# Softmax weights of every second attention job scaled by a product with a diagonal

## The chip, the cores and the metric

The kernel runs on one core of one Trainium2 chip. The metric is the device time of one execution in microseconds. Three executions of the kernel before took 646.78 to 647.22, median 647.11.

## The reference

Two transformer layers over 256 rows of 1024 columns, in float32. The first layer's mixer is an NSA attention (compressed, selected and window branch, gated per head), the second's is a MoBA attention, which at this length is plain causal attention; each mixer is followed by a layer norm, a SwiGLU network and another layer norm. Cut to what the change touches:

```
# NSA, per head, for the selected and the window branch
s = (q @ k.T) * scale                 # masked: key position <= row
p = softmax(s)
o = g0 * o_cmp + g1 * (p_sel @ v_sel) + g2 * (p_win @ v_win)
# MoBA, per head
p = softmax((q @ k.T) * scale)        # same mask
o = p @ v
```

## The kernel before, in words

The weights of all layers come as 1 MB units (`stream`) through SyncE's queue into `raw`. For each unit ACT rounds it to `w_hi` (L458) and DVE makes the rest `w_lo` (L736); PE multiplies rows by weights with three products per tile (L1102 to L1104). That is most of PE's work.

The change lies in the attention stages, which the function `attend` of each engine writes out. There is one for NSA (16 jobs; job i is a pair of heads, even i for the selected branch and odd i for the window branch) and one for MoBA (8 jobs, numbers 16 to 23 over all, each a pair of heads). A job is a pair of heads h = 0, 1 by 256 rows in two halves of 128. Half 0 has 128 keys, half 1 has 256. For job i:

- PE, `scores` (L1293, masks L1299): q by k into banks of `ps`, with head h on partitions 64h to 64h + 63, after the exponentials of job i - 2 (`p_ready`).
- DVE, `row_maxima` (L910): two reductions.
- ACT, `exp` (L588): four exponentials into `probs` in the arena, which give the row sums too. `probs` has two buffers, taken by i % 2.
- DVE, `scale_probs` (L918, then L926 in NSA or L929 in MoBA): the reciprocal of the sums, then four multiplications of `probs` in place by it (and by the gate of the head in NSA). Signals `p_scaled`.
- PE, `turn_probs` (L1313): twelve transpositions of 64 partitions x 128 columns, six blocks by two parts, into `pT_ps`; part 0 and part 1 lie on partitions 0 to 63 and 64 to 127 and go to different banks. It waits for `p_scaled` and for the copy of the job before.
- ACT: copies `pT_ps` to `probsT` (L458), signals `pT_ready`.
- PE, `weigh_values` (L1324 in even NSA jobs, L1327, L1330): v by probsT. ACT and DVE then split the output into `a_hi` and `a_lo`.

PE's order of pieces is fixed by the loop of its `attend`: scores of job i + 2, turning of job i, weighing of job i - 1. In the last two jobs of a stage a half unit of the output weights takes the place of the scores. DVE's order is row maxima of i + 2, scaling of i + 1, `a_lo` of i - 2. ACT's is `a_hi` of i - 2, copy of i, exponentials of i + 2. The engines are tied by semaphores alone. In DVE's code `link` makes an instruction wait for the one before it.

The line of the turning, with the part's rows `of`:

```
last = nc.tensor.transpose(pT_ps[:, n, part, :], probs[of, b, at:at + P], ident[of, of])
```

GpSimd makes the constants (identities, masks) at the start and signals `consts` at the end of that list.

Of the kernel before, what the change touches and what calls it, by code (L numbers as in the profile page):

```python
# [23 lines left out]
HD = 64  # L24
NH = 16
KV = 4
HALF = 2
P = 128
# [31 lines left out]
def build(nc, x_rows, x_cols, stream, w_gates, w1, w2, cpos, positions, norms, out):  # L60
# [4 lines left out]
    ALU = mybir.AluOpType  # L65
# [3 lines left out]
    with ExitStack() as ctx:  # L69
        def sb(name, shape, dt=f32):  # L70
            return ctx.enter_context(nc.sbuf_tensor(name, shape, dt))
# [16 lines left out]
        arena = sb("arena", [P, 8192])  # L88

        values = arena[:, 0:2048].rearrange("p (h n) -> p h n", h=HALF)
        probs = arena[:, 3072:4608].rearrange("p (b n) -> p b n", b=2)
        probsT = arena[:, 4608:6144].rearrange("p (b n) -> p b n", b=2)
        silu = arena[:, 6144:6656].rearrange("p (h n) -> p h n", h=HALF)
# [27 lines left out]
        gates = sb("gates", [P, HALF, NH, 3])  # L123
        neg_max = sb("neg_max", [P, JOBS, HALF, 2])
        sums = sb("sums", [P, JOBS, HALF, 2])
        coef = sb("coef", [P, JOBS, HALF, 2])
# [8 lines left out]
        ident = sb("ident", [P, P])  # L135
        ident_b = sb("ident_b", [P, P], bf16)
        causal = sb("causal", [P, 2, P], bf16)
        ident_o = sb("ident_o", [P, P], bf16)
        cmp_mask = sb("cmp_mask", [P, HALF, 16])
        row_ok = sb("row_ok", [P, HALF])  # L140
        own_head = sb("own_head", [P, 8])
# [62 lines left out]
        p_scaled = sem("p_scaled")  # L204
# [77 lines left out]
        pT_ps = ps[:, 4:6, 0:384].rearrange("p q (n r) -> p n q r", r=HD)  # L282
# [9 lines left out]
        set_ps = ps[:, 4:6, :].rearrange("p b (t r) -> p (b t) r", r=S)  # L292
        hT_ps = ps[:, 2, :].rearrange("p (h t r) -> p h t r", h=HALF, t=2)

        def s_bank(b, h):

            return 2 * (1 - b) + h
# [58 lines left out]
        def _(gp):  # L356
            steps = [0]

            def link(ins):

                steps[0] += 1
                ins.then_inc(g_step, 1)
                gp.wait_ge(g_step, steps[0])
# [16 lines left out]
            nc.gpsimd.memset(hid_rows[:, :], 0.0)  # L380
            nc.gpsimd.memset(ident_b[:, :], 0.0)
            nc.gpsimd.memset(ident_o[:, :], 0.0)
            link(nc.gpsimd.memset(ident[:, :], 0.0))
            for m in (ident, ident_b):
                nc.gpsimd.affine_select(out=m[:, :], in_=m[:, :], compare_op=ALU.not_equal, fill=1.0, base=0,
                                        pattern=[[-1, P]], channel_multiplier=1)

            nc.gpsimd.affine_select(out=causal[:, :, :], in_=causal[:, :, :], compare_op=ALU.is_ge, fill=NEG,
                                    base=0, pattern=[[0, 2], [-1, P]], channel_multiplier=1)

            link(nc.gpsimd.affine_select(out=ident_o[:, :], in_=ident_o[:, :], compare_op=ALU.not_equal, fill=1.0,
                                         base=-HD, pattern=[[-1, P]], channel_multiplier=1))
            nc.gpsimd.affine_select(out=ident_o[:, :], in_=ident_o[:, :], compare_op=ALU.not_equal, fill=1.0,
                                    base=HD, pattern=[[-1, P]], channel_multiplier=1)

            nc.gpsimd.affine_select(out=cmp_mask[:, :, :], in_=cmp_mask[:, :, :], compare_op=ALU.is_ge, fill=NEG,
                                    base=1 - CB, pattern=[[P, HALF], [-CS, 16]], channel_multiplier=1)

            nc.gpsimd.affine_select(out=row_ok[:, :], in_=row_ok[:, :], compare_op=ALU.is_ge, fill=0.0,
                                    base=1 - CB, pattern=[[P, HALF]], channel_multiplier=1)  # L400

            link(nc.gpsimd.affine_select(out=both_parts[:, :], in_=both_parts[:, :], compare_op=ALU.not_equal, fill=1.0,
                                         base=0, pattern=[[-1, 48]], channel_multiplier=1))
            link(nc.gpsimd.affine_select(out=both_parts[:, :], in_=both_parts[:, :], compare_op=ALU.not_equal, fill=1.0,
                                         base=-48, pattern=[[-1, 48]], channel_multiplier=1))
            link(nc.gpsimd.affine_select(out=own_head[:, :], in_=own_head[:, :], compare_op=ALU.is_ge, fill=0.0,
                                         base=0, pattern=[[-16, 8]], channel_multiplier=1))
            nc.gpsimd.affine_select(out=own_head[:, :], in_=own_head[:, :], compare_op=ALU.is_ge, fill=0.0,
                                    base=15, pattern=[[16, 8]], channel_multiplier=-1)
# [3 lines left out]
                                         base=-HD, pattern=[[0, 2], [-1, P]], channel_multiplier=1))  # L413
            link(nc.gpsimd.memset(causal_o[0:HD, :, :], 0.0))
            nc.gpsimd.affine_select(out=causal_o[0:HD, :, :], in_=causal_o[0:HD, :, :], compare_op=ALU.is_ge, fill=NEG,
                                    base=HD, pattern=[[0, 2], [-1, P]], channel_multiplier=1).then_inc(consts, 1)
# [303 lines left out]
        def _(dve):  # L720
# [3 lines left out]
            def link(ins):  # L724

                steps[0] += 1
                ins.then_inc(v_step, 1)
                dve.wait_ge(v_step, steps[0])
# [115 lines left out]
            for kv in range(2):  # L844
                for q in range(2):
                    src = set_ps[HD * q:HD * (q + 1), 2 * kv:2 * kv + 2, :].rearrange("p b (n j) -> p j b n", j=CS)
                    for part in range(2):
                        lo = HD * part
                        last = nc.vector.tensor_tensor(
                            blocks[lo:lo + HD, kv, :, q:KV:2, :], src[:, :, :, part:part + NCMP],  # L850
                            cpos_sb[lo:lo + HD, kv, :].unsqueeze(2).unsqueeze(3).to_broadcast([HD, CS, 2, NCMP]), ALU.add)
# [11 lines left out]
            for m in range(2):  # L863
                last = nc.vector.tensor_copy(
                    hid_rep[:, m, :, :].rearrange("p b (g r n) -> p (b g) r n", g=2, r=4),
                    hidT[:, m, 1, :, :].unsqueeze(2).to_broadcast([P, KV, 4, 16]))
# [8 lines left out]
            for hb in range(2):  # L875
                last = nc.vector.tensor_tensor(
                    vcz[:, hb, :, :], ps[:, 1, 64 * (hb + 1):64 * (hb + 2)].unsqueeze(1).to_broadcast([P, 8, HD]),
                    own_head[:, :].unsqueeze(2).to_broadcast([P, 8, HD]), ALU.mult)
# [25 lines left out]
            def attend(jobs, job, j0, a0, u):  # L904
                def row_maxima(i):
                    b = i % 2
                    dve.wait_ge(s_ready, j0 + i + 1)
                    for half in range(HALF):
                        keys = P * (half + 1)
                        last = nc.vector.tensor_reduce(  # L910
                            neg_max[:, j0 + i, half, :],
                            ps[:, s_bank(b, 0):s_bank(b, 1) + 1, P * half:P * half + keys], AX.X, ALU.max, negate=True)
                    last.then_inc(max_ready, 1)

                def scale_probs(i):

                    dve.wait_ge(p_ready, j0 + i + 1)
                    link(nc.vector.reciprocal(coef[:, j0 + i, :, :], sums[:, j0 + i, :, :]))  # L918
                    for half in range(HALF):
                        keys = P * (half + 1)  # L920
                        for h in range(2):
                            at = slice(2 * P * half + h * keys, 2 * P * half + (h + 1) * keys)
                            one_over_sum = coef[:, j0 + i, half, h:h + 1]
                            if j0 == 0:
                                gate = gates[:, half, i // 2 * 2 + h, 1 + i % 2:2 + i % 2]
                                last = nc.vector.tensor_scalar(probs[:, i % 2, at], probs[:, i % 2, at],  # L926
                                                               one_over_sum, gate, ALU.mult, ALU.mult)
                            else:
                                last = nc.vector.tensor_scalar(probs[:, i % 2, at], probs[:, i % 2, at],  # L929
                                                               one_over_sum, None, ALU.mult)  # L930
                    last.then_inc(p_scaled, 1)

                def outputs_lo(i):
                    t = job(i)[0]
                    dve.wait_ge(a_hi_ready, a0 + t + 1)
                    minus(a_lo[:, :, t, :], out_ps(t), a_hi[:, :, t, :].bitcast(f32)).then_inc(a_lo_ready, 1)

                row_maxima(0)
                if j0 == 0:
                    rest_to(u + 2)  # L940
                row_maxima(1)
                scale_probs(0)
                if j0 > 0:
                    scale_probs(1)
                rest_to(u + 2)
                for i in range(jobs):
                    if i + 2 < jobs:
                        row_maxima(i + 2)
                    if (j0 == 0 or i > 0) and i + 1 < jobs:
                        scale_probs(i + 1)  # L950
                    if i >= 2 and job(i - 2)[4]:
                        outputs_lo(i - 2)
                    if i >= jobs - 2:
                        rest_to(u + 3 + i - (jobs - 2))
                for i in range(jobs - 2, jobs):
                    if job(i)[4]:
                        outputs_lo(i)
# [141 lines left out]
        def _(pe):  # L1099
# [203 lines left out]
            def turn_probs(i_all):  # L1303
                b = i_all % 2
                pe.wait_ge(p_scaled, i_all + 1)
                if i_all > 0:
                    pe.wait_ge(pT_ready, i_all)
                blocks_of = [256 * half + h * P * (half + 1) for h in range(2) for half in range(HALF)]
                blocks_of += [256 + h * S + P for h in range(2)]
                for n, at in enumerate(blocks_of):  # L1310
                    for part in range(2):
                        of = slice(HD * part, HD * (part + 1))
                        last = nc.tensor.transpose(pT_ps[:, n, part, :], probs[of, b, at:at + P], ident[of, of])  # L1313
                last.then_inc(pT_done, 1)

            def weigh_values(job, j0, i, a0):
# [254 lines left out]
```

## Time and profile before

| | |
|---|---|
| median of 3 executions | 647.11 us |
| profiled execution | 646.68 us |
| its span in the trace | 644.9 us |
| PE busy in the span | 630.9 us, 98% |
| DVE busy | 398.6 us, 62% |
| ACT busy | 310.3 us, 48% |
| NSA attention stage | about 82 to 130 us in the span |
| MoBA attention stage | about 409 to 433 us in the span |

The span runs from the first to the last instruction that the profiler recorded; the execution's time is 1.8 us longer. PE's clock was granted at full speed in all slices but the first and last of the page's row (0.997 over the span). Busy times of matmuls are those of the records, which overlap: each lasts longer than the step from its start to the next one's. Steps below are therefore taken from start to start.

### The profile page before, as it was taken

To read this page: it belongs to the slowest core of one execution; us is meant where nothing else is said; L and a number is where in the kernel's file an instruction comes from. 1 tells how busy PE (TensorE), PEld (TensorE's weight loads), DVE (VectorE), ACT (ScalarE), POOL (GpSimd) and SP (SyncE) were. 2 spreads that over 40 slices of the span, in tenths; PEclk is the share of its full clock that TensorE was granted. 3 is DMA by queue.
4 is the path that set the end of the run, shared out by engine and by line. 5 is a ranking of instruction groups with operands and counts; after the bars stand their busy time and mean duration, and the time that the engine had idled before them with its cause. 6 is when DMAs were issued, how large, how long until landed. Compare 5 with 4: busy or idle time off the path is not lost.

```text
span 644.9 us, 8838 instructions
## 1 busy us (share of the span) xinstructions
PE 630.9 (98%) x3435; PEld 506.4 (79%) x3435; DVE 398.6 (62%) x507; ACT 310.3 (48%) x437; POOL 22.6 (4%) x68
## 2 busy tenths in 40 slices
PE   8999999999999999999999999999999999999995
PEld 6777766688888888888877888768888888888884
DVE  5885688867664445545577755777674454555436
ACT  6573589834544443333453454784454333344420
POOL 4000000001000000000000000000100000000002
PEclk9999999999999999999999999999999999999998
DMA  8993420036565555455533653323567445555301
GB/s 308 396 359 137 150 113 2 22 114 241 211 261 196 195 183 178 175 186 189 195 131 135 257 196 130 131 82 116 196 264 249 176 176 186 190 192 195 131 0 65
DMA packets 18720, 113.05 MB, mean 175 GB/s; under 512 B 2817, under 2 KB 3329, under 8 KB 6017
## 3 DMA queue, kind: packets, MB, share of 16 engines
q1 hardware_dynamic: 16528, 102.65, 43.6%
q10 hardware_dynamic: 1008, 5.77, 2.3%
q0 software_dynamic: 1152, 4.19, 2.0%
q8 instruction: 22, 0.36, 0.2%
q14 instruction: 10, 0.07, 0.0%
HBM read 111.56 MB, written 1.05 MB: 175 GB/s over the span
## 4 chain that ended last, share of the span: by engine, by line
PE 87%; DVE 7%; ACT 3%; DMA 1%; issue 1%; SPq 1%; DVEq 0%; ACTq 0%
PE ps L1102 25%; PE ps L1104 25%; PE ps L1103 25%; PE ps L1293 2%; PE ps L1393 2%; ACT arena L588 2%; DMA raw<-stream 1%; DVE arena L926 1%; DVE neg_max L910 1%; PE ps L1184 1%; PE ps L1233 1%; DVE w_lo L736 1%; PE ps L1327 1%; ACT w_hi L458 1%; PE ps L1313 1%
## 5 line engine op out<-in xcount | busy, mean ns | idle before, releaser
L736 DVE TENSOR_TENSOR w_lo<-raw,w_hi 128x2048 fp32r<-128x2048 f32 (+2 forms) x101 | 220.2, 2185 | 103.9 <-ACT w_hi L458 103.3
L458 ACT ACTIVATE w_hi<-raw 128x2048 fp32r<-128x2048 f32 (+2 forms) x101 | 184.8, 1834 | 103.0 <-PE ps L1104 91.1
L1102 PE MATMUL ps<-w_hi,a_hi 128*128 128x512 f32 x580 | 230.5, 397 | 1.6 <-DVE w_lo L736 1.1
L1104 PE MATMUL ps<-w_hi,a_lo 128*128 128x512 f32 x580 | 226.3, 390 | 0.0
L1103 PE MATMUL ps<-w_lo,a_hi 128*128 128x512 f32 x580 | 226.0, 390 | 0.0
L1102 PEld LDWEIGHTS ps<-w_hi,a_hi 128*128 128x128 f32 x580 | 108.9, 188 | 26.8 <-DVE w_lo L736 3.6
L1104 PEld LDWEIGHTS ps<-w_hi,a_lo 128*128 128x128 f32 x580 | 108.9, 188 | 23.3
L1103 PEld LDWEIGHTS ps<-w_lo,a_hi 128*128 128x128 f32 x580 | 109.1, 188 | 21.2
L1102 PE MATMUL ps<-w_hi,h_hi 128*128 128x512 f32 x160 | 62.4, 390 | 0.0
L1104 PE MATMUL ps<-w_hi,h_lo 128*128 128x512 f32 x160 | 62.3, 390 | 0.0
L1103 PE MATMUL ps<-w_lo,h_hi 128*128 128x512 f32 x160 | 62.3, 389 | 0.0
L636 ACT ACTIVATE arena<-ps 128x512 f32<-128x512 f32 x18 | 10.8, 598 | 68.4 <-PE ps L1104 68.4
L458 ACT ACTIVATE h_hi<-ps 128x512 fp32r<-128x512 f32 x20 | 12.0, 599 | 60.2 <-PE ps L1393 60.2
L588 ACT ACTIVATE arena<-ps,neg_max 128x128 f32<-128x128 f32 (+1 forms) x96 | 39.6, 453 | 0.9 <-DVE neg_max L910 0.9
L1037 DVE TENSOR_TENSOR arena<-arena,ps 128x512 f32<-128x512 f32 x18 | 12.4, 687 | 37.9 <-ACT arena L636 37.9
L1104 PEld LDWEIGHTS ps<-w_hi,h_lo 128*128 128x128 f32 x160 | 30.1, 188 | 6.3
L1103 PEld LDWEIGHTS ps<-w_lo,h_hi 128*128 128x128 f32 x160 | 30.0, 188 | 6.2
L1102 PEld LDWEIGHTS ps<-w_hi,h_hi 128*128 128x128 f32 x160 | 30.0, 188 | 6.1
L458 ACT ACTIVATE arena<-ps 128x768 f32<-128x768 f32 (+2 forms) x29 | 24.0, 832 | 18.0 <-PE ps L1104 11.8
L736 DVE TENSOR_TENSOR h_lo<-ps,h_hi 128x512 fp32r<-128x512 f32 x20 | 13.8, 690 | 28.5 <-ACT h_hi L458 28.5
L910 DVE TENSOR_REDUCE neg_max<-ps 128x2 f32<-128x256 f32 (+1 forms) x48 | 24.3, 550 | 7.4 <-PE ps L1299 7.4
L431 POOL TENSOR_TENSOR rstd<-var_eps,minus_half 128x1 f32<-128x1 f32 x8 | 7.9, 993 | 490.5 <-DVE var_eps L984 490.5
(165 smaller groups left out, 484.5 us busy)
## 6 DMA issues: line engine op xcount, KB each, us to landing
raw<-stream SPq DMA_DIRECT2D x94, 1024.0 KB, 4.8
arena<-w ACTq DMA_DIRECT2D x4, 1024.0 KB, 13.8
rows<-norms POOLq DMA_DIRECT2D x8, 512.0 KB, 4.7
x_cols_raw<-x_cols SPq DMA_DIRECT2D x4, 256.0 KB, 6.0
raw<-stream SPq DMA_DIRECT2D x2, 512.0 KB, 7.1
x<-x_rows ACTq DMA_DIRECT2D x1, 1024.0 KB, 4.8
out<-x SPq DMA_DIRECT2D x3, 256.0 KB, 2.0
raw<-stream ACTq DMA_DIRECT2D x2, 256.0 KB, 4.5
```

Source lines behind the costliest of these rows:

```text
L431: nc.gpsimd.tensor_tensor(rstd[:, l, half:half + 1], var_eps[:, l, half:half + 1], minus_half[:, :], ALU.pow).then_inc(rstd_ready, 1)
L458: return nc.scalar.activation(dst, src, ACT.Copy, scale=scale)
L588: last = nc.scalar.activation(probs[:, b, at:at + keys], ps[:, s_bank(b, h), P * half:P * half + keys], ACT.Exp, bias=neg_max[:, j0 + i, h ...
L636: nc.scalar.activation(silu[:, :, :], ps[:, 0:2, 0:FC], ACT.Silu).then_inc(silu_ready, 1)
L736: return nc.vector.tensor_tensor(dst, a, b, ALU.subtract)
L910: last = nc.vector.tensor_reduce(neg_max[:, j0 + i, half, :], ps[:, s_bank(b, 0):s_bank(b, 1) + 1, P * half:P * half + keys], AX.X, ALU.ma ...
L1037: nc.vector.tensor_tensor(h_rows[:, :, :], silu[:, :, :], ps[:, 0:2, FC:2 * FC], ALU.mult).then_inc(h_ready, 1)
L1102: nc.tensor.matmul(dst, hi, m_hi, start=start, stop=False)
L1103: nc.tensor.matmul(dst, hi, m_lo, start=False, stop=False)
L1104: return nc.tensor.matmul(dst, lo, m_hi, start=False, stop=stop)
L1293: nc.tensor.matmul(ps[:, s_bank(b, h), P * half:P * half + keys], qT[on, q, P * half:P * (half + 1)], kk[on, k, 0:keys], start=half == 0, ...
L1393: last = nc.tensor.transpose(hT_ps[:, half, t, :], h_rows[:, half, P * t:P * (t + 1)], ident[:, :])
```

## The change

In jobs with odd i, `scale_probs` no longer multiplies `probs`. It multiplies the reciprocals by the gates (in NSA) and then a half identity `ident_h` (row r has its one at column r mod 64) by the four factors of each row. That makes `coef_diag`, 128 x 4 x 64: for each head and half a diagonal of the factors in each of the two parts. `turn_probs` then multiplies `probs` by the diagonal (`matmul`, stationary `probs`, moving `coef_diag`) where it transposed. Even jobs stay as they are. `coef_diag` has one buffer, in arena columns 2048 to 2303, which hold nothing else in these stages.

```
+        coef_diag = arena[:, 2048:2304].rearrange("p (n c) -> p n c", n=4)
...
+        ident_h = sb("ident_h", [P, HD])
...
+        def scaled_while_turned(i):
+
+            return i % 2 == 1
...
+            nc.gpsimd.memset(ident_h[:, :], 0.0)
...
+            nc.gpsimd.affine_select(out=ident_h[:, :], in_=ident_h[:, :], compare_op=ALU.not_equal, fill=1.0,
+                                    base=0, pattern=[[-1, HD]], channel_multiplier=1)
...
+            nc.gpsimd.affine_select(out=ident_h[:, :], in_=ident_h[:, :], compare_op=ALU.not_equal, fill=1.0,
+                                    base=-HD, pattern=[[-1, HD]], channel_multiplier=1)
...
                     dve.wait_ge(p_ready, j0 + i + 1)
                     link(nc.vector.reciprocal(coef[:, j0 + i, :, :], sums[:, j0 + i, :, :]))
+                    if scaled_while_turned(i):
+                        if j0 == 0:
+                            link(nc.vector.tensor_tensor(coef[:, i, :, :], coef[:, i, :, :],
+                                                         gates[:, :, i // 2 * 2:i // 2 * 2 + 2, 1 + i % 2], ALU.mult))
+                        nc.vector.tensor_tensor(
+                            coef_diag, ident_h[:, :].unsqueeze(1).to_broadcast([P, 4, HD]),
+                            coef[:, j0 + i, :, :].rearrange("p h n -> p (h n)").unsqueeze(2).to_broadcast([P, 4, HD]),
+                            ALU.mult).then_inc(p_scaled, 1)
+                        return
...
+                coef_of = [2 * half + h for h in range(2) for half in range(HALF)] + [2, 3]
                 for n, at in enumerate(blocks_of):
                     for part in range(2):
                         of = slice(HD * part, HD * (part + 1))
-                        last = nc.tensor.transpose(pT_ps[:, n, part, :], probs[of, b, at:at + P], ident[of, of])
+                        if scaled_while_turned(i_all):
+                            last = nc.tensor.matmul(pT_ps[:, n, part, :], probs[of, b, at:at + P],
+                                                    coef_diag[of, coef_of[n], :], start=True, stop=True)
+                        else:
+                            last = nc.tensor.transpose(pT_ps[:, n, part, :], probs[of, b, at:at + P], ident[of, of])
                 last.then_inc(pT_done, 1)
```

On DVE, in the NSA stage, scaling of job 1, row maxima of job 4 and scaling of job 3 follow one another. `arena` is where `probs` and `coef_diag` lie. Before:

```order
L918 RECIPROCAL coef<-sums 128x4 [waits p_ready]
L926 TENSOR_SCALAR arena<-arena,coef,gates 128x128 [waits v_step]
L926 TENSOR_SCALAR arena<-arena,coef,gates 128x128
L926 TENSOR_SCALAR arena<-arena,coef,gates 128x256 x2
L910 TENSOR_REDUCE neg_max<-ps 128x2 [waits s_ready]
L910 TENSOR_REDUCE neg_max<-ps 128x2
```

With the change, at the same place:

```order
L929 RECIPROCAL coef<-sums 128x4 [waits p_ready]
L932 TENSOR_TENSOR coef<-coef,gates 128x4 [waits v_step]
L934 TENSOR_TENSOR arena<-ident_h,coef 128x256 [waits v_step]
L921 TENSOR_REDUCE neg_max<-ps 128x2 [waits s_ready]
L921 TENSOR_REDUCE neg_max<-ps 128x2
```

Four multiplications have made room for two, and nothing else on DVE has changed its place. On PE, in the NSA stage, scores of job 5, turning of job 3 and weighing of job 2 follow one another. Before:

```order
L1293 MATMUL ps<-kk,qT 128x128 [waits p_ready]
L1293 MATMUL ps<-kk,qT 128x128
L1293 MATMUL ps<-kk,qT 128x256 x2
L1299 MATMUL ps<-causal,ident_b 128x2x128 x2
L1299 MATMUL ps<-warm_in,ident_o 128x2x128 x2
L1313 MATMUL ps<-ident,arena 128x64 [waits pT_ready,p_scaled]
L1313 MATMUL ps<-ident,arena 128x64 x11
L1324 MATMUL ps<-arena,blocks_mem 128x256 [waits pT_ready]
```

With the change:

```order
L1319 MATMUL ps<-warm_in,ident_o 128x2x128 x2
L1335 MATMUL ps<-arena 128x64 [waits pT_ready,p_scaled]
L1335 MATMUL ps<-arena 128x64 x11
L1349 MATMUL ps<-arena,blocks_mem 128x256 [waits pT_ready]
```

The place and the waits are the same; the kind of the twelve is another.

## Rows read from the trace of the kernel before

**Rows 1.** The page, busy time and share of the span, TensorE.

```profile
PE 630.9 (98%) x3435; PEld 506.4 (79%) x3435; DVE 398.6 (62%) x507; ACT 310.3 (48%) x437; POOL 22.6 (4%) x68
```

**Rows 2.** The chain that ended last, NSA stage: start us, us, engine, line.

```profile
94.54 1.02 DVE neg_max L910 x2
...
95.68 1.26 DVE arena L926 x4
```

**Rows 3.** Timeline of PE, NSA stage: start us, us, engine, line, operation, count.

```profile
91.41 0.59 PE L1313 MATMUL ps<-ident,arena 64*128 64x64 f32 x12 [0.24 <-DVE arena L926]
91.92 0.70 PE L1324 MATMUL ps<-arena,blocks_mem 128*128 128x256 f32 x2
...
93.35 0.93 PE L1293 MATMUL ps<-kk,qT 64*128 64x128 f32 x8
...
94.33 0.54 PE L1313 MATMUL ps<-ident,arena 64*128 64x64 f32 x12
94.80 0.65 PE L1327 MATMUL ps<-arena 128*64 128x256 f32 x4
...
95.60 0.93 PE L1293 MATMUL ps<-kk,qT 64*128 64x128 f32 x8
...
96.98 0.59 PE L1313 MATMUL ps<-ident,arena 64*128 64x64 f32 x12 [0.24 <-DVE arena L926]
```

**Rows 4.** Timeline of DVE, NSA stage, same columns.

```profile
95.48 0.17 DVE L918 RECIPROCAL coef<-sums 128x4 f32<-128x4 f32 x1
95.68 1.24 DVE L926 TENSOR_SCALAR arena<-arena,coef,gates 128x128 f32<-128x128 f32 x4
```

**Rows 5.** Timeline of ACT, NSA stage.

```profile
94.91 0.81 ACT L458 ACTIVATE arena<-ps 128x768 f32<-128x768 f32 x1 [0.46 <-PE ps L1313]
```

**Rows 6.** Timeline of ACT, MoBA stage.

```profile
418.13 0.92 ACT L458 ACTIVATE arena<-ps 128x768 f32<-128x768 f32 x1
...
420.67 0.97 ACT L458 ACTIVATE arena<-ps 128x768 f32<-128x768 f32 x1
```

**Rows 7.** Timeline of PE, MoBA stage.

```profile
412.72 0.39 PE L1330 MATMUL ps<-arena 128*64 128x128 f32 x4
413.24 0.93 PE L1293 MATMUL ps<-kk,qT 64*128 64x128 f32 x8
...
415.82 0.93 PE L1293 MATMUL ps<-kk,qT 64*128 64x128 f32 x8
...
416.81 0.59 PE L1313 MATMUL ps<-ident,arena 64*128 64x64 f32 x12
...
420.71 0.93 PE L1293 MATMUL ps<-kk,qT 64*128 64x128 f32 x8
...
421.97 0.58 PE L1313 MATMUL ps<-ident,arena 64*128 64x64 f32 x12
```

**Rows 8.** Groups of instructions by form: busy us, mean ns of one, idle before.

```profile
L766 DVE TENSOR_TENSOR turn<-rows,cos 128x256 f32<-128x256 f32 x7 | 3.0, 422 | 6.2 <-ACT rows L458 6.2
```

**Rows 9.** The same view, the turnings of all 24 jobs.

```profile
L1313 PE MATMUL ps<-ident,arena 64*128 64x64 f32 x288 | 13.7, 228 | 2.9 <-DVE arena L926 2.5
```

**Rows 10.** Timelines of PE and its weight loads (PEld), at 59 and 93 us.

```profile
59.18 1.06 PE L1256 MATMUL ps<-w2v_sb,arena 128*128 128x64 f32 x8
...
59.13 0.97 PEld L1256 LDWEIGHTS ps<-w2v_sb,arena 128*128 128x128 f32 x8
...
93.35 0.52 PEld L1293 LDWEIGHTS ps<-kk,qT 64*128 64x128 f32 x8 [0.17 <-issue]
...
94.22 0.50 PEld L1313 LDWEIGHTS ps<-ident,arena 64*128 64x128 f32 x12
```

**Rows 11.** Timeline of PE, turning of NSA job 1.

```profile
85.83 0.59 PE L1313 MATMUL ps<-ident,arena 64*128 64x64 f32 x12 [1.05 <-DVE arena L926]
```

**Rows 12.** Timelines of POOL (end of its list of constants) and DVE (first user).

```profile
8.79 0.40 POOL L415 TENSOR_SCALAR_AFFINE_SELECT warm_in<-warm_in 64x256 bf16<-64x256 bf16 x1
...
18.80 0.16 DVE L813 CAST pos_f<-pos_i 128x2 f32<-128x2 int32 x1
```

## The prediction

> **What bounds the kernel now.** I read the page first: PE is busy 98% of the span [rows 1]. So an instruction added to PE costs its whole length wherever PE has no waiting in front of it, and time saved elsewhere is worth only the waits of PE that it removes. The question is therefore how much PE waits in the attention stages, and for whom.
>
> The chain of the NSA stage [rows 2] repeats every 5.57 us, a pair of jobs: row maxima of an even job on DVE, then the scaling of the odd job before it (L926), then PE's turning, weighing and scoring. DVE's scaling of an odd job is on the path. PE's own rows [rows 3] give the pieces, start to start: turning an odd job 0.51 (91.41 to 91.92), weighing an even one 1.43, scoring 0.98, turning an even job 0.47, weighing an odd one 0.80, scoring 0.98. Together 5.17. The next odd turning would start at 96.58; it starts at 96.98. PE therefore waits 0.40 per pair, all of it ahead of the odd turning. DVE's rows [rows 4] say for whom: reciprocal at 95.48, four scalings from 95.68 that last 1.24, to 96.92. Ahead of even turnings PE waits for nothing (93.35 + 0.98 = 94.33). ACT is behind PE here: it idled 0.46 before its copy of an even job's turned weights [rows 5].
>
> In the MOBA stage ACT sets the pace: its copies of two successive jobs lie 2.54 apart with nothing idle between [rows 6], 5.08 a pair. PE has room there: 0.28 ahead of the turning of job 5 (420.71 to 421.97 is 1.26, where the same piece takes 0.99 at 415.82) [rows 7]; the same 1.26 stands before the turnings of jobs 2 and 4; and 0.20 before the scores at 413.24, which come 0.52 after the last weighing where 0.32 is usual.
>
> **The change part by part.**
>
> *Removed on DVE:* in each odd job four scalings, from recip to the start of the turning 1.50 us in NSA (95.48 to 96.98). *Added:* one product with the gates of 128x4, which I take like the step from reciprocal to scaling, 0.20 [rows 4], and one diagonal of 128x256 with broadcast inputs, 0.42 by the like operation at L766 [rows 8]. New way: 0.20 + 0.20 + 0.42 + 0.06 for the signal = 0.88, so 0.62 earlier. A MOBA job has no gate product; it saves about as much, and its waits of 0.28 are covered. Since the wait is 0.40 in NSA, that much is the most it can give per pair there; the rest makes DVE idle.
>
> *Added on PE:* twelve turnings of an odd job become true f32 products. Neither stationary nor moving width changes (128 and 64 columns, 64 partitions), so what counts is how a true f32 product is carried out. A transposition is one weight load and one product: 288 in the trace for 24 jobs of 12 [rows 9]. The f32 products of L1256 are 4 in the code and 8 in the trace, each with its own load. So 12 pairs of instructions become 24. Their pace comes from [rows 10]. For L1256, 64 moving columns as here, 8 products take 1.06 with the last 0.275 long: (1.06 - 0.275)/7 = 0.112 apart, and so are their loads: (0.97 - 0.19)/7 = 0.11. That is for all 128 partitions. With 64 partitions the two halves of the array work at once: the 8 loads of the scores (L1293) come in 0.52, which is four couples 0.11 apart, and the 12 loads of a turning in 0.50, six couples 0.07 apart; by its products (0.54 long, last one 0.22) 0.063 apart. So a turning is 6 couples at 0.063 = 0.38 now, and 12 couples at 0.11 = 1.32 after the change: **0.94 more** for each odd job. The bounds: at the pace of transpositions 24 pairs would take 12 x 0.063 = 0.76, 0.38 more; with no overlap of the halves 24 x 0.112 = 2.69, 2.31 more. I take 0.94, since L1293 has the same operands' shape (64 partitions, 128 columns loaded, true f32).
>
> The terms above stand without a page. The Trainium skill, "TensorE: Matmul & The Clock Gate", section Terms, calls transpose mode four times faster for FP32, and so speaks against this change: by it the turning would grow from 0.38 to 1.52, 1.14 more. My rows give a factor of 3.5. It is a rival below.
>
> *PE in NSA, eight odd jobs.* Job 1: PE idled 1.05 before its turning [rows 11], so all of the 0.62 counts: 0.94 - 0.62 = +0.32. Jobs 3 to 13, six pairs: the wait of 0.40 goes and 0.94 comes, +0.54 each, +3.24. Is anything late next? After the change a pair takes PE 5.17 + 0.94 = 6.11; DVE is done with the even maxima at 95.48; 0.88 later, at 96.36, the diagonal would be there, and PE gets through its scores only at 96.58. ACT's pair is 5.08 in MOBA [rows 6], and in NSA it has one output copy fewer. So PE is the bound, and the order of queues hides the rest. Job 15: a weight unit's products run ahead of its turning, no wait to give, +0.94. Sum **+4.5**.
>
> *PE in MOBA, four odd jobs:* 4 x 0.94 = 3.76, less the waits on PE that take it up: 0.20 + 3 x 0.28 [rows 7] = 1.04. Sum **+2.7**. PE's pair becomes 4.54 (two scores, two weighings, two turnings) + 0.94 = 5.48, over ACT's 5.08, so ACT no longer sets the pace. The DVE saving is worth nothing here.
>
> *At nothing:* POOL's memset and two selections for the half identity. They go into a list that ends at 9.19, and each select is under 0.41 like the last one; DVE first waits for these constants before its row at 18.80 [rows 12]. With that cover gone they would cost under 1 us. The diagonal lies in arena columns that no one uses in these stages, and it is written only after the odd job before it was turned, which the chain p_ready implies, so no wait is added. ACT's and the DMA queues' work is the same.
>
> Sum: 4.5 + 2.7 = **+7.2 us**. The profiled execution took 646.68 (span 644.9 and 1.8 around it); with the change 653.9. The median of the runs is 647.11, so 654.3. Behind each stage PE works on without a gap, so nothing gives the shift back.
>
> **The rivals.**
>
> *Fourfold products:* if each of the 24 pairs takes twice a transposition's pace of 0.063 per couple, the turning is 4 x 0.38 = 1.52, 1.14 more instead of 0.94; twelve times 0.20 on top gives +9.6, **656.7**. For it: loads and products of true f32 come doubled in number and longer each [rows 9, 10]. Against: the 0.11 between couples of loads at L1293. Chance 0.17. The page named above would have it so.
>
> *No overlap of the load with the product or between halves:* loads and products one after another within a half give 12 x (0.11 + 0.056) = 1.98, 1.60 more, 12 x 0.66 over my sum, **662**; with the halves in turn 2.31 more, **671**. Against: the loads of L1256 are as far apart as its products, so one hides the other. Chance 0.10 together.
>
> *Faster, because the products slip under what PE waits for:* the place is the odd turning, and the mechanism is that DVE's diagonal is ready 0.62 sooner. If the turning stayed at 0.47 to 0.51 a pair would fall from 5.57 to 5.17: -0.6 - 6 x 0.40 = -3.0, and MOBA stays with ACT: **644.1**. The point from which it decides is what the products add: under about 0.33 the time falls. It would need f32 products at the transpositions' pace and count. Chance 0.03.
>
> *No change:* at the lower bound, 0.38 more, NSA gives -0.24 - 6 x 0.02 + 0.38, MOBA +0.5: **647.6**. Chance 0.04. That the compiler might make one-pass products of them would lead here.
>
> *My forecast:* +0.94 a job. Chance 0.66. Its own range is 651.5 (MOBA's ACT takes up more of it, and DVE's 0.62 counts in full) to 656.
>
> **How the numbers follow.** The likeliest is 654.3. The range 651 to 660 holds the forecast and the fourfold case, 0.83, and leaves out the serial case above and the two below. Faster by over 0.2% (1.3 us, about what a measurement of this kernel can tell from none) 0.03, within it 0.04, slower 0.93.
>
> **What would show it.** Right: twice as many products at the new line L1335 in the trace as in the code (288 for 12 jobs), loads near 190 ns, an odd turning of about 1.4 us, a pair of 6.1 in NSA; no wait of PE ahead of odd turnings; DVE busy several us less. Wrong: an odd turning under 0.9, or one of 2 and more; PE still idle before odd turnings, which would mean that the diagonal comes late; or a MOBA stage that is longer by less than 2, which would mean that ACT's pace hid more than I counted.

## The result and the profile after

The changed kernel takes 652.70 us (median of six executions, 652.41 to 652.99), the kernel before 647.16 in the same series: 1.0087 times as long, 95% interval 1.0077 to 1.0098, or 5.5 us more. Forecast were 654.3, in a range of 651 to 660. The direction, the mechanism and the place were right; the size was 1.6 us too large, and the account below shows in which terms. One slow execution (1297.77 us, of e4) is in no ratio below.

The chain by engine on the page of the kernel before, then the busy times and the chain of the changed kernel:

```profile
PE 87%; DVE 7%; ACT 3%; DMA 1%; issue 1%; SPq 1%; DVEq 0%; ACTq 0%
```

```profile
PE 638.8 (98%) x3579; PEld 517.9 (80%) x3579; DVE 391.6 (60%) x479; ACT 310.6 (48%) x437; POOL 23.6 (4%) x71
...
PE 94%; DVE 2%; DMA 2%; ACT 1%; SPq 1%; issue 0%; DVEq 0%
```

Against [rows 1] PE has 144 more products and is 7.9 us busier, DVE is 7.0 us less busy, and PE has gone from 87% of the page's chain to 94%. DVE's share of the chain has fallen from 7% to 2%, because PE waits for it less.

The timeline of PE in the NSA stage (start, us, engine, line, operation, count), where [rows 3] stood before; L1335 are the new products, L1338 the transpositions of even jobs, L1313 now the scores:

```profile
95.32 0.54 PE L1338 MATMUL ps<-ident,arena 64*128 64x64 f32 x12
95.79 0.65 PE L1352 MATMUL ps<-arena 128*64 128x256 f32 x4
...
96.59 0.93 PE L1313 MATMUL ps<-kk,qT 64*128 64x128 f32 x8
...
97.56 1.45 PE L1335 MATMUL ps<-arena 64*128 64x64 f32 x24
98.95 0.70 PE L1349 MATMUL ps<-arena,blocks_mem 128*128 128x256 f32 x2
...
103.60 1.45 PE L1335 MATMUL ps<-arena 64*128 64x64 f32 x24
```

Twelve products in the code are 24 in the trace. The odd turning starts 0.97 after the scores (97.56 against 96.59), with no wait, and lasts 1.39, where it was 0.51 after a wait of 0.40. Only job 1 still waits for DVE: what were 1.05 [rows 11] are 0.41. A pair of jobs takes 6.04 (97.56 to 103.60) instead of 5.57. DVE's timeline in the same pair, where [rows 4] stood:

```profile
95.52 1.02 DVE L921 TENSOR_REDUCE neg_max<-ps 128x2 f32<-128x256 f32 x2 [1.07 <-PE ps L1319]
96.46 0.17 DVE L929 RECIPROCAL coef<-sums 128x4 f32<-128x4 f32 x1
96.66 0.17 DVE L932 TENSOR_TENSOR coef<-coef,gates 128x4 f32<-128x4 f32 x1
96.86 0.42 DVE L934 TENSOR_TENSOR arena<-ident_h,coef 128x256 f32<-128x256 f32 x1
```

The steps 0.20 and 0.20 and the 0.42 are as costed; the diagonal is there at 97.28, 0.28 before PE gets to it. DVE now waits 1.07 for PE's scores, where it waited 0.56 before; in these pairs PE, which waited for DVE, does so no more. The weight loads of that turning and the groups by form (busy us, mean ns, idle before):

```profile
97.46 1.42 PEld L1335 LDWEIGHTS ps<-arena 64*128 64x128 f32 x24
```

```profile
L1335 PE MATMUL ps<-arena 64*128 64x64 f32 x288 | 17.9, 270 | 0.5 <-DVE arena L934 0.4
L1335 PEld LDWEIGHTS ps<-arena 64*128 64x128 f32 x288 | 17.1, 188 | 1.8 <-issue 1.0 <-DVE arena L934 0.7
```

Twenty-four loads in 1.42 with the last 0.19 long are twelve couples 0.11 apart, the pace taken from the loads of the scores in [rows 10].

**Where the 5.7 us between the two spans came from.** The products of weights are the same 2268 in both traces, so the start of the k-th in one can be set against the k-th in the other. PE of the changed kernel is late by

| products of weights near (us in the trace before) | late by | what lies between |
|---|---|---|
| 10.1 | -0.11 | |
| 18.9 | 0.18 | start, third weight unit: +0.29 |
| 121.2 | 3.27 | NSA jobs 1 to 13: +3.09 |
| 131.1 | 4.20 | NSA job 15: +0.93 |
| 346.2 | 3.82 | second normalisation: -0.38 |
| 423.3 | 5.27 | MoBA jobs 1 to 5: +1.45 |
| 433.5 | 5.74 | MoBA job 7 and the stage's end: +0.47 |

Elsewhere it moves by less than 0.1. NSA gives 4.0 and MoBA 1.9; two terms of 0.3 to 0.4 with opposite signs lie outside the stages that the change is about.

### The profile page after: what moved, and what is told of

Its sections match the earlier page's. It is cut to its first block, busy times and chain, and to the rows that moved or that the text cites. A ratio compares the mean times of both kernels' runs of the same rounds, so it can differ in the third digit from the quotient of the medians.

```text
span 650.7 us, 9103 instructions
## 1 busy us (share of the span) xinstructions
PE 638.8 (98%) x3579; PEld 517.9 (80%) x3579; DVE 391.6 (60%) x479; ACT 310.6 (48%) x437; POOL 23.6 (4%) x71
## 3 DMA queue, kind: packets, MB, share of 16 engines
HBM read 111.56 MB, written 1.05 MB: 173 GB/s over the span
## 4 chain that ended last, share of the span: by engine, by line
PE 94%; DVE 2%; DMA 2%; ACT 1%; SPq 1%; issue 0%; DVEq 0%
PE ps L1122 26%; PE ps L1124 25%; PE ps L1123 25%; PE ps L1313 3%; PE ps L1335 3%; PE ps L1352 2%; PE ps L1418 2%; DMA raw<-stream 2%; PE ps L1204 1%; PE ps L1253 1%; PE ps L1157 1%; PE ps L1165 1%; PE ps L1319 1%; PE ps L1349 1%; PE ps L1355 1%; PE ps L1338 1%
## 5 line engine op out<-in xcount | busy, mean ns | idle before, releaser
L647 ACT ACTIVATE arena<-ps 128x512 f32<-128x512 f32 x18 | 10.8, 598 | 68.3 <-PE ps L1124 68.3
```

## The experiments

**One stage at a time.**

```
def scaled_while_turned(i):
-    return i % 2 == 1
+    return i % 2 == 1 and i < NSA_JOBS      # e1; i >= NSA_JOBS in e2. DVE's call passes j0 + i
```

> Only the eight odd NSA jobs are changed; MoBA is as before. Theory (PE's longer odd turning, less PE's waits): the traces of before and of the change differ by 4.0 us over the NSA stage, so 651.2. Rival (the price comes mostly from somewhere common to both stages, such as constants or code): less than 3 us, under 650.

> Only the four odd MoBA jobs are changed. Theory: 1.9 us as in the two traces, 2.4 inside the stage and 0.5 given back at its end, where PE's wait for the last a_lo parts shrinks, so 649.1. Rival (my prediction's count, nothing given back): 2.7, so 649.9. The two stages together should come to the whole change, 5.5.

Measured: 650.82 against 646.93 (ratio 1.0059, 1.0042 to 1.0076), +3.9; and 649.16 (1.0036, 1.0021 to 1.0050), +2.2. NSA came as expected, and by the method of the table the stage gives 4.0 in e1 too. For MoBA the time alone decides little: 1.9 or 2.7 over this series' 646.93 would be 648.8 or 649.6, and the five executions lie between 648.66 and 650.62. The trace of e2 decides: PE is late by 0.54 before the stage and by 2.49 after it, so MoBA costs 1.95. The two times add up to 6.1, a bit over the whole 5.5, and part of that is counted twice: both kernels carry POOL's new constants, of which more below.

**DVE's part without PE's.** PE transposes all jobs as before; the softmax weights of odd jobs stay unscaled, which is left out of this kernel.

```
-   if scaled_while_turned(i_all):
-       last = nc.tensor.matmul(pT_ps[:, n, part, :], probs[...], coef_diag[...], start=True, stop=True)
-   else:
-       last = nc.tensor.transpose(...)
+   last = nc.tensor.transpose(...)
```

> DVE makes the diagonal as in the change, but PE transposes all jobs as before, so the weights of odd jobs stay unscaled. Theory: in NSA the wait of 1.05 before job 1 shrinks by 0.6 and six waits of 0.40 go, in MoBA almost nothing: 3.0 less, 644.1, with a pair of NSA jobs at 5.17. Rival (DVE's time is hidden anyway): 647.2.

Measured: 643.37 (0.9943, 0.9926 to 0.9960), -3.6. PE's timeline of this kernel, the two even turnings a pair apart and the odd one between them:

```profile
93.62 0.53 PE L1334 MATMUL ps<-ident,arena 64*128 64x64 f32 x12
...
95.86 0.54 PE L1334 MATMUL ps<-ident,arena 64*128 64x64 f32 x12
96.33 0.70 PE L1345 MATMUL ps<-arena,blocks_mem 128*128 128x256 f32 x2
...
98.73 0.53 PE L1334 MATMUL ps<-ident,arena 64*128 64x64 f32 x12
```

A pair is 5.11 long, and the odd turning (95.86) takes 0.47, no longer 0.51: without a wait its loads start 0.11 ahead of its products (95.75 against 95.86), and behind a wait 0.01 (91.40 against 91.41), so a wait removed is worth 0.04 to 0.06 more than the row of the wait shows. In the NSA stage PE gains 3.4 by the method of the table; in MoBA it gains nothing. So the saving on DVE is real, and with short turnings it is worth just PE's waits.

**PE's part without DVE's.** The kernel before, with true f32 products by the identity in odd jobs.

```
-   last = nc.tensor.transpose(pT_ps[:, n, part, :], probs[of, b, at:at + P], ident[of, of])
+   if i_all % 2 == 1:
+       last = nc.tensor.matmul(pT_ps[:, n, part, :], probs[of, b, at:at + P], ident[of, of], start=True, stop=True)
+   else:
+       last = nc.tensor.transpose(...)
```

> DVE scales all jobs as before, and PE turns odd jobs by a true f32 product with the identity. Theory: the odd turning lies behind the scaling on the one path, so each of the eight pays its full 0.94, 7.5, a pair in NSA is 6.5, and MoBA pays 1.9 to 2.7: 656.6 to 657.4. Rival (PE and DVE add up independently, the waits stay worth 3.0): 652.7 + 3.0 = 655.7. Rival (the waits ahead of odd turnings take it up): 652.7.

Measured: 1.0166 times as long (1.0145 to 1.0186), which is 657.7; the three executions that count took 656.86 to 658.53, the first of them profiled. Its odd turnings are 6.55 apart, and DVE is waited for as before:

```profile
92.44 1.55 PE L1314 MATMUL ps<-ident,arena 64*128 64x64 f32 x24 [0.24 <-DVE arena L926]
93.93 0.70 PE L1328 MATMUL ps<-arena,blocks_mem 128*128 128x256 f32 x2
...
98.99 1.55 PE L1314 MATMUL ps<-ident,arena 64*128 64x64 f32 x24 [0.24 <-DVE arena L926]
```

The turning takes 1.49 behind a wait. The waits don't take the longer turning up, since it stands behind them on the same path: that rival falls. The one in which the parts add was put at 655.7, with 3.0 for DVE's part; with the 3.6 that e3 measured it is 656.3, and only the traces separate it. In NSA the parts nearly add: e4 pays 7.7 there, e3 gains 3.4, and the change pays 4.0. In MoBA they do not: e3 gains nothing, yet e4 pays 2.5 and the change 1.9. With DVE's scaling kept and a longer turning, PE waits for DVE in MoBA too: the turnings of jobs 3 and 5 start 1.14 after the scores, where 0.97 is usual without a wait.

```profile
424.00 0.93 PE L1293 MATMUL ps<-kk,qT 64*128 64x128 f32 x8
...
425.14 1.55 PE L1314 MATMUL ps<-ident,arena 64*128 64x64 f32 x24
```

**Why the products cost what they do.** The change, with the same twelve products in another order:

```
-   for n, at in enumerate(blocks_of):
-       for part in range(2):
+   for part, n in ([(p, k) for p in range(2) for k in range(6)] if odd
+                   else [(p, k) for k in range(6) for p in range(2)]):
```

> The change with the odd jobs' twelve products in another order: the six of partitions 0 to 63 first, then the six of 64 to 127. Theory (the two halves of the array load and multiply at once only if they alternate in the code): 24 loads 0.11 apart make the odd turning 2.7 instead of 1.38, 1.3 more in each of twelve jobs, +15.7: 668.4. Rival (PE takes the loads in whatever order lets halves overlap, or the loads are not the bound): 652.7.

Measured: 665.38 (1.0278, 1.0262 to 1.0293), 12.7 over the change, where 15.7 were expected.

```profile
94.48 2.39 PE L1338 MATMUL ps<-arena 64*128 64x64 f32 x24
96.80 0.70 PE L1352 MATMUL ps<-arena,blocks_mem 128*128 128x256 f32 x2
```

```profile
94.37 2.36 PEld L1338 LDWEIGHTS ps<-arena 64*128 64x128 f32 x24
```

The turning takes 2.32 instead of 1.39. PE does not rearrange the loads so that the halves overlap: the code's alternation does it. The size was off because the loads came 0.094 apart ((2.36 - 0.19)/23) and not 0.11.

**Every job.** `scaled_while_turned` is always true, with two buffers of the diagonal.

> All 24 jobs use the diagonal (two buffers of it). Theory (PE is the bound and every turning costs 0.91 more): NSA eight times, MoBA four times 0.91 on top of the change, +10.9: 663.6; the further DVE time saved is worth nothing. Rival (DVE or ACT were still the bound ahead of even turnings): well under that, 658.

Measured: 663.50 (1.0256, 1.0241 to 1.0272), 10.8 over the change. The even turnings grew from 0.47 to 1.38 (97.02 to 98.40), and each of twelve cost its 0.9:

```profile
97.02 1.45 PE L1335 MATMUL ps<-arena 64*128 64x64 f32 x24
98.40 0.65 PE L1352 MATMUL ps<-arena 128*64 128x256 f32 x4
```

**Can the wait be had without PE's price?** Three tries. First, the order on DVE alone, on the kernel before:

```
+   if j0 == 0 and i >= 2 and i % 2 == 0 and i + 1 < jobs:
+       scale_probs(i + 1)              # ahead of row_maxima(i + 2), and not again behind it
```

> The kernel before, with one thing moved on DVE: in NSA the scaling of an odd job comes ahead of the row maxima of the even job after it (six places). Theory (PE waits 0.40 ahead of each odd turning because the scaling stands behind the maxima): the scaling is done before PE is through its scores, the waits go, 6 x 0.40 = 2.4 less, 644.8. Rival (the maxima come 1.45 later, ACT's exponentials with them, and PE waits for ACT's copy instead): 647 or slower.

Measured: 652.63 (1.0088, 1.0075 to 1.0102), 5.6 slower, and the rival holds. A wait of ACT has come in, and then one of PE on ACT:

```profile
98.30 0.37 ACT L588 ACTIVATE arena<-ps,neg_max 128x128 f32<-128x128 f32 x1 [1.76 <-DVE neg_max L910]
```

```profile
94.81 0.59 PE L1316 MATMUL ps<-ident,arena 64*128 64x64 f32 x12 [0.35 <-DVE arena L926]
...
100.06 0.93 PE L1296 MATMUL ps<-kk,qT 64*128 64x128 f32 x8 [0.66 <-ACT arena L588]
...
101.56 0.34 PE L1316 MATMUL ps<-ident,arena 64*128 64x64 f32 x4 [0.35 <-DVE arena L926]
```

The even turnings are 6.75 apart (94.81 to 101.56) and it is they that now wait for DVE. In the order of before, DVE does the even job's maxima as soon as PE's scores are there (94.54) and the odd job's scaling after them. Here it idles 0.78 for ACT's exponentials of the odd job, scales, and comes to the maxima only after that. ACT has idled 1.76 by the time it can start the next exponentials, and PE's scores wait for their end.

Second, one load and one product each: the odd jobs' weights and their diagonal in float32r, so these operands are rounded.

```
-   probs[of, b, at:at + P], coef_diag[of, coef_of[n], :]
+   odd_probs(of, at, P), coef_r[of, coef_of[n], :]      # float32r, in the network's idle h_lo, h_hi, last_hi;
+                                                        # ACT's exponentials and DVE's diagonal are written there
```

> The change with weights and diagonal of odd jobs in float32r, so the products are of rounded operands. Theory (a float32r product is one load and one product, but its load takes as long as one of a true f32 product): six couples at 0.11, a turning of about 0.8, 0.28 more than a transposition, a pair in NSA of 5.41 instead of 5.57: -0.3 - 6 x 0.16 + 0.28 and about +0.3 in MoBA, 646.5. Rival (with 64 columns it takes as many passes as true f32): 652.7.

Measured: 645.19 (0.9971, 0.9961 to 0.9982), 1.8 faster than before. Twelve loads and twelve products a turning:

```profile
96.34 0.28 PE L1343 MATMUL ps<-last_hi,h_lo 64*128 64x64 f32 x2
...
97.10 0.70 PE L1357 MATMUL ps<-arena,blocks_mem 128*128 128x256 f32 x2
...
101.68 0.28 PE L1343 MATMUL ps<-last_hi,h_lo 64*128 64x64 f32 x2
```

The turning takes 0.76 and starts 0.90 after the scores, where 0.97 is usual, so the pair takes 5.34 (96.34 to 101.68), a little better than the 5.41 forecast; in job 15, where nothing is waited for, the float32r turning costs 0.22. The time is 1.3 under the 646.5 expected: the six pairs give more, MoBA's 0.3 did not come (+0.03 in the trace), and 0.38 come from the matter at 346 us below. Each load takes 0.19 as in the change, DVE does the same operations, and there are half as many loads and products; with that the kernel is 7.5 faster than the change. So the price was the doubled loads and products.

Third, POOL takes two of the four scalings of odd NSA jobs:

```
+   last = nc.gpsimd.tensor_scalar(probs[:, 1, P * h:P * (h + 1)], ..., coef[:, i, 0, h:h + 1], gates[...], ALU.mult, ALU.mult)
-   for half in range(HALF):
+   for half in range(1 if shared else 0, HALF):
```

> The kernel before; in odd NSA jobs POOL takes the two scalings of half 0 (128 columns each) and DVE keeps the two of half 1. PE's work is as before. Theory (PE waits 0.40 per pair for the scaling, and anything that ends it 0.40 earlier without costing PE gives what the DVE part alone gave): POOL took 1.29 for 512 columns, so about 0.4 each here; reciprocal to turning falls from 1.50 to 1.0 to 1.2, six waits shrink by 0.3 to 0.4 and the one before job 1 by 0.3 to 0.5: 644.1 to 645.2. Rival (POOL's start and signal eat it, or both slow down on the same memory): a pair stays at 5.57, 647.

Measured: 646.14 (0.9987, 0.9978 to 0.9996), 0.9 faster. The pair is still 5.55 long. POOL has become what the turning waits for:

```profile
95.74 1.06 POOL L446 TENSOR_SCALAR arena<-arena,coef,gates 128x128 f32<-128x128 f32 x2 [4.50 <-DVEq L930]
```

Two operations of 128 columns take 1.06. They start 0.33 after DVE's reciprocal (95.41) and so end 1.39 after it; DVE alone ended 1.44 after it [rows 4]. DVE's own two end at 96.48, so POOL's come last. In the trace only 0.2 of the gain is made by the end of the NSA jobs; 0.38 appears at 346 us and belongs to the matter below. So mostly the rival.

Last of this line, float32r only where PE had a wait ahead, in NSA jobs 1 to 13:

> As the float32r kernel, but only in the seven odd NSA jobs that have a wait of PE ahead of them (1 to 13); job 15 and all of MoBA as before. Theory (where PE has no wait ahead, a float32r turning only adds its 0.25 to 0.28; MoBA's four gave and cost nothing, -1.52 flat in the trace): 0.25 less than the kernel with twelve, 644.9. Rival (the gain comes from MoBA too, through its DVE time): slower than that one, 645.5 or more.

Measured: 645.03 (0.9969, 0.9958 to 0.9980). It is the fastest of the kernels that scale all jobs, but 0.16 below the one with twelve jobs is less than the two intervals can tell apart. The rival, a gain from MoBA, is excluded by the medians: it would have made this one slower.

**The two small terms outside the stages.** First the constants alone, added to the kernel before:

```
+   nc.gpsimd.memset(ident_h[:, :], 0.0)
+   nc.gpsimd.affine_select(out=ident_h[:, :], ...)      # twice
```

> The kernel before with nothing but POOL's three new instructions for the half identity, which nobody reads. Theory (they are what delays PE near 19 us: kernels with them have an instruction load at 12 us and their third weight unit lands later): PE is 0.3 to 0.5 later than in the trace of before from 18.9 us on, and stays so: about 647.4. Rival (their time is hidden, as predicted): no shift at 18.9, 647.0.

Measured: 647.11 against 646.92 (1.0002, 0.9993 to 1.0012), so the time alone settles nothing. The trace does: PE is late by 0.04 at 10.1 us and by 0.57 at 18.9, and stays so. ACT's rounding of the third unit shows for what, in the kernel before and then in this one:

```profile
14.64 1.92 ACT L458 ACTIVATE w_hi<-raw 128x2048 fp32r<-128x2048 f32 x1 [1.61 <-DMA raw<-stream]
```

```profile
15.21 1.92 ACT L464 ACTIVATE w_hi<-raw 128x2048 fp32r<-128x2048 f32 x1 [2.12 <-DMA raw<-stream]
```

It waited 2.12 for the unit; in the kernel before 1.61. Over all fourteen traces the wait is 1.94 to 2.14 in the nine kernels with the constants and 1.60 to 1.62 in the five without. An 8 KB load of instructions at 12.1 to 12.9 us stands in the nine, and in none of the five. That the load holds up the unit is likely from this, not shown. POOL's own list grew by more than its three new instructions, which take 0.14, 0.23 and 0.24 in the changed kernel: it ends at 10.57 there (10.00 in this one), and at 9.19 before.

```profile
10.17 0.40 POOL L426 TENSOR_SCALAR_AFFINE_SELECT warm_in<-warm_in 64x256 bf16<-64x256 bf16 x1
```

Then DVE's list, padded with 16 one-column memsets in the first network:

> The kernel before with 16 memsets of one column in DVE's list in the first network, where DVE idles. Theory (the 0.46 that DVE idles ahead of a normalisation near 341 us hangs on how many instructions stand ahead of it in DVE's list; the change removes 16): the idling goes or moves elsewhere, PE is 0.35 earlier from 346 us on, 646.7. Rival (it hangs on something else that the change moves): it stays at 0.46, 647.0.

Measured: 646.68 against 646.92 (0.9997, 0.9987 to 1.0007), again within noise; in the trace PE gains 0.34 between 341 and 346 us, as expected. The row that changes is the normalisation, in the kernel before and then in this one:

```profile
341.45 1.42 DVE L1005 SCALAR_TENSOR_TENSOR x<-x,rstd,rows 128x512 f32<-128x512 f32 x2 [0.46 <-DVE x L991]
```

```profile
340.97 1.42 DVE L1006 SCALAR_TENSOR_TENSOR x<-x,rstd,rows 128x512 f32<-128x512 f32 x2
```

The idle time of 0.46 is there in the kernels whose DVE list is as long as before up to this place (before, e2, e4, e7, e11) and in none of the others, whether theirs is shorter (by 16 instructions in the change) or longer (by 16 here). That fits an idle time that hangs on the place in the list. What DVE waits for there stays open; no load of instructions falls into the idle time of the kernel before, the nearest ones begin at 335.7 and 342.1.

## Why the prediction was right, and by how much it was off

- *The bound and the waits* held. In NSA PE waited only ahead of odd turnings, 0.40 a pair; the DVE part alone gave 3.4 there where I counted 3.0, and nothing in MoBA.
- *The price of the turning* held: 0.94 forecast, 0.91 measured (0.47 to 1.38) where nothing is waited for and 0.98 behind a wait (0.51 to 1.49). The products doubled and the couples of loads came 0.11 apart. The fourfold rival would have made the turning's 0.38 into 1.52. The couples came 0.11 apart against the 0.063 of transpositions, twelve instead of six, which is a factor of 3.5. The Trainium skill, "TensorE: Matmul & The Clock Gate", section Terms, calls transpose mode four times faster for FP32; by this trace the rule is a little too dear here.
- *NSA, +4.5 forecast, 4.0 measured.* Job 1 (+0.32, measured 0.35) and job 15 (+0.94, 0.93) were right. The term that failed in size is "+0.54 each" for the six pairs: it was 0.46 (5.577 to 6.035). I put 0.94 on top of a turning of 0.51; but the 0.51 contains 0.04 that belongs to the wait, as the DVE part shows, and the price was 0.91.
- *MoBA, +2.7 forecast, 1.9 measured.* Up to the last weighing it was 2.5 (that product is 6.25 late, the stage's first scores were 3.79 late). The step that did not hold is "nothing gives the shift back". At the end of the stage PE waits for an `a_lo` part before it goes on to the products of weights. Before, DVE came late to that part, because it was still at the rest of a weight unit until 432.99. Now the attention comes later and the rest of the unit is done first (437.53), so that DVE takes the part as soon as ACT has made `a_hi`. From the start of the last row of weighing to the first product PE took 0.96 (432.52 to 433.48) and takes 0.44 (438.77 to 439.21). The kernel before, then the changed one:

```profile
430.70 2.29 DVE L736 TENSOR_TENSOR w_lo<-raw,w_hi 128x2048 fp32r<-128x2048 f32 x1
432.91 0.89 DVE L736 TENSOR_TENSOR a_lo<-ps,a_hi 128x256 fp32r<-128x256 f32 x2
433.48 0.47 PE L1102 MATMUL ps<-w_hi,a_hi 128*128 128x512 f32 x1 [0.57 <-DVE a_lo L736]
```

```profile
435.24 2.29 DVE L747 TENSOR_TENSOR w_lo<-raw,w_hi 128x2048 fp32r<-128x2048 f32 x1
438.64 0.42 DVE L747 TENSOR_TENSOR a_lo<-ps,a_hi 128x256 fp32r<-128x256 f32 x1 [1.11 <-ACT a_hi L469]
439.21 0.47 PE L1122 MATMUL ps<-w_hi,a_hi 128*128 128x512 f32 x1
```

- *Two sentences of the forecast on MoBA.* A stage longer by less than 2 was named as a sign that ACT's pace hides more than counted. The sign came true (1.9), but for the reason above. And "The DVE saving is worth nothing here" holds for turnings of the old length (e3); with the longer ones it is worth 0.5, as e4 shows, which keeps DVE's work and pays 2.5.
- *"At nothing"* for POOL's constants was wrong by 0.3 to 0.5: no engine waited for the list, as I said, but a load of instructions and a later weight unit came with it (+0.29 in the changed kernel, +0.53 in e11). The 16 instructions fewer on DVE, which I had not costed, gave 0.38 back at 346 us. The two nearly cancel, which is luck.
- *The rivals.* The faster case needed products that add under 0.33; float32r adds 0.29 to the turning's own length and 0.22 to the time, and with it the kernel is faster. The place and the point from which it decides were right, for another data type. In the sum of the serial case no row shows the 0.056. The nearest that was measured is e5, where loads and products of one half follow one another 0.094 apart, under the 0.11 of that sum's first term alone.

Forecast less measured is 7.2 - 5.7 = 1.5 in the traces: 0.5 in NSA, 0.3 in the MoBA jobs, 0.5 at MoBA's end, 0.1 left over from the start and the normalisation, and 0.1 by which the second trace was ahead at 10 us.

## What to carry to other kernels

Replacing transpositions by true f32 products in order to save another engine's multiplication costs two loads and two products for each, where a transposition has one and one; where PE is the bound, that pays only if the engine relieved makes PE wait longer than the products add. Read the saving from PE's waits and not from the other engine's busy time: here 7.0 us of DVE's busy time were worth 3.4, as long as PE's work stayed the same (e3). And before an order is turned to cut one wait, look at who takes the moved piece's output: the maxima of e7 fed ACT, and waits of 0.40 became pairs that are 1.2 longer.

## What was not expected

- A small edit whose own work nobody waits for moved PE by 0.3 to 0.5 us twice: three more constants on POOL (step at 18.9 us, with an instruction load at 12.1 to 12.9), and 16 one-column memsets on DVE (0.46 of idle time at 341 us, there or not). A difference of 0.1% between two such kernels need not come from the edit's own work.
- Loads and products of one half of the array alone came 0.094 apart, closer than the 0.112 of products over all 128 partitions in [rows 10].
- Two POOL operations of 128 columns with two factors took 1.06 us, while 512 columns of a product of two tensors took 1.29 on the same engine (x<-x,rows at L426 of the kernel before).
